# RWKV chunks: decay sums in level 0, values turned in level 2, constants' products out, a small reciprocal in the close

### What does this kernel compute?

```python
h = rms_norm(x, norm_mix_g); z = h @ w_in
# RWKV-7 head group, z (T, cols), 8 heads of 64
z = z + (token_shift(z) - z) * mu
r, k, v, w_lo, a_lo, g_lo = _split(z, RWKV_COLS)
w = jnp.exp(-jnp.exp(-jax.nn.softplus(-(w0 + jnp.tanh(w_lo) @ w2)) - 0.5))
a = jax.nn.sigmoid(a0 + a_lo @ a2)
g = jax.nn.sigmoid(g_lo) @ g2
kk = (k * k_k); kk = kk / max(norm(kk), 1e-12)
k = k * (1.0 + (a - 1.0) * k_a)
# per token: S = S*w + (S a_)b_^T + v k^T ; y = S r    with a_ = -kk, b_ = kk*a
y = rwkv7_scan(r, w, k, v, -kk, kk * a)
y = (y - mean) * lax.rsqrt(var + RWKV_LN_EPS) * ln_g + ln_b
y = (y + sum(r * k * r_k) * v) * g
# then: x + [o_gla, y] @ w_out, cross-attention into mem, SwiGLU FFN, final rms_norm
```

### Which lines change?

In the preparation of chunk c+2 the sums of the decays and their exponentials move from level 1 and 2 into level 0, and the turn of the values and its copy from level 1 into level 2. The products of constants in the chunk loop and at the end of the close go. The small tiles `mid` and `last` are held for four chunks. In the close the variances become one column per head, the square root and the reciprocal run on 8 columns, and the result is spread by a copy and a product with the identity. In the first stage the loads, the roundings and the order of the first rows move, and chunk 1's sums stand behind tile v3 instead of in its middle. Two memory sums and, in the last two chunks, a memory product move behind what they stood in front of.

```diff
--- before.py
+++ after.py
@@ -265,12 +265,11 @@
                     sp.dma_start(tok[:, c, :], rows[c]).then_inc(x_landed[c], 16)
-                    if c == 5:
-                        sp.dma_start(k.con[:, P:], k.sources[0][:, P:]).then_inc(k.others_loaded, 16)
-                    if c == 2:
+                    if c == 3:
                         load_w(0)
...
                         load_w(1)
+                sp.dma_start(k.con[:, P:], k.sources[0][:, P:]).then_inc(k.others_loaded, 16)
                 load_w(2)
@@ -418,7 +417,7 @@
                         keys.logits(1)
-                    elif at == amid("v3"):
+                    elif at == end_of("v3"):
                         keys.cumsum(1)
@@ -469,11 +468,11 @@
                 pe.wait_ge(k.loaded, 32)
-                for c in range(6):
+                for c in range(5):
                     turn_rows(c)
...
                 products(0, 0)
-                for c in range(6, NC):
+                for c in range(5, NC):
                     turn_rows(c)
@@ -677,11 +676,11 @@
                 for c in range(0, NC, 2):
+                    if c == 2:
+                        rest_w(0)
                     pool.wait_ge(rounded, c + 1)
...
                                             ALU.subtract).then_inc(even_split, 1)
-                    if c == 2:
-                        rest_w(0)
                     if c == 4:
@@ -856,9 +855,12 @@
                 gain(1)
-                for c in range(1, NC - 1, 2):
+                gain(2)
+                rest_h(1)
+                gain(3)
+                for c in range(3, NC - 1, 2):
+                    rest_h(c)
                     gain(c + 1)
-                    rest_h(c)
                     gain(c + 2)
@@ -919,8 +921,8 @@
 
-PREP_PE = ("key_norms", "decay_logits", "rate_logits", "gates", "turn_v", "cumsum", "bonus", "turn_a", "turn_b", "turn_k")
-PREP_ACT = ("key_roots", "loras", "decays", "rates", "gates", "keep_v", "down", "ends", "up", "bonus", "keep_a", "keep_b",
+PREP_PE = ("key_norms", "decay_logits", "rate_logits", "gates", "cumsum", "turn_v", "bonus", "turn_a", "turn_b", "turn_k")
+PREP_ACT = ("key_roots", "loras", "decays", "rates", "gates", "down", "ends", "up", "keep_v", "bonus", "keep_a", "keep_b",
             "keep_k")
@@ -935,9 +937,9 @@
 FIN_DVE = ("keep_h", "entered", "state_sum", "state")
-CLOSE_PE = ("means", "variances")
+CLOSE_PE = ("means", "variances", "inv_stds")
 CLOSE_ACT = ("centred_sq", "roots")
-CLOSE_DVE = ("bonus_v", "with_bias", "bonus_gated", "gates_gained", "centred", "gained", "inv_std", "normed", "written")
+CLOSE_DVE = ("bonus_v", "with_bias", "bonus_gated", "gates_gained", "centred", "gained", "inv_std", "inv_wide", "normed", "written")
 
@@ -1186,7 +1188,7 @@
 
-HELD = 3
+HELD, ENDS_HELD = 3, 4
 
@@ -1264,7 +1266,7 @@
         self.outer = shared.cut("outer")(BLOCK * BLOCK, slice(0, P // BLOCK * RH)).rearrange("p (s t) -> p s t", t=BLOCK)
-        self.mid, self.last = ([sb(f"{n}{u}", [P, RT]) for u in range(HELD)] for n in ("mid", "last"))
+        self.mid, self.last = ([sb(f"{n}{u}", [P, RT]) for u in range(ENDS_HELD)] for n in ("mid", "last"))
 
@@ -1368,6 +1370,10 @@
 
+def inv_std(t):
+    return t.yroot[:, 0, 0:RH]
+
+
 def over_chunks(core):
@@ -1426,15 +1432,14 @@
         self.dve_prep(c, "rate_bias")
-        if c == LAST:
-            self.act_prep(c, "gates")
+        self.act_prep(c, "up")
         for f in range(RT):
...
         nc, pe, k, t, bank, mm = self.nc, self.pe, self.k, self.t, self.t.bank, self.nc.tensor.matmul
-        self.act_prep(c, "rates" if c in EARLY else "keep_v")
+        self.act_prep(c, "gates" if c == LAST else "rates")
         for f in range(RT):
@@ -1444,7 +1449,7 @@
             return
-        self.act_prep(c, "up")
+        self.act_prep(c, "keep_v")
         self.dve_prep(c, "bonus_rk")
@@ -1453,7 +1458,7 @@
             pe.wait_ge(t.gram_dve, at(GRAM_DVE, "gram2", c))
-        for n, x, last_read in ((7, t.ar[:, :, 0, :], "up"), (6, t.bt, "bonus" if c == LAST else "up"),
+        for n, x, last_read in ((7, t.ar[:, :, 0, :], "up"), (6, t.bt, "bonus" if c == LAST else "up" if c in EARLY else "keep_v"),
                                 (turn_k_bank(c), t.kt, "up" if c == 1 else "keep_a")):
@@ -1521,8 +1526,6 @@
         keys.act_prep(c, "keep_k")
-        if c:
-            pe.wait_ge(memory.by_dve, done_by(MEM_DVE, f"added{c - 1}_1"))
         p, px = t.p[c % HELD], t.px[c % 2]
@@ -1546,6 +1549,8 @@
         p, px = t.p[c % HELD], t.px[c % 2]
+        if c:
+            pe.wait_ge(memory.by_dve, done_by(MEM_DVE, f"added{c - 1}_1"))
         pe.wait_ge(t.fin_act, at(FIN_ACT, "keep_w", c))
@@ -1594,14 +1599,18 @@
         pe.wait_ge(t.close_act, at(CLOSE_ACT, "centred_sq", c))
-        mm(bank[:, 7, :], const["pair_ones"], flat2(t.ysq[:, :, :]), start=True, stop=True).then_inc(t.close_pe, 1)
+        for f in range(RT):
+            ins = mm(bank[:, 7, 2 * f:2 * f + 2], t.ysq[:, f, :], const["pair_ones"][:, 0:P:RN], start=True, stop=True)
+        ins.then_inc(t.close_pe, 1)
         gla_rows.product(pe, bank[:, 4, :], 0, (3,))
-        gla_rows.product(pe, bank[:, 5, :], 1, range(4))
+        gla_rows.product(pe, bank[:, 5, :], 1, (0,))
+        pe.wait_ge(t.close_dve, at(CLOSE_DVE, "inv_wide", c))
+        for f in range(RT):
+            ins = mm(bank[:, 6, f * P:(f + 1) * P], t.ysq[:, f, :], const["ident"], start=True, stop=True)
+        ins.then_inc(t.close_pe, 1)
+        gla_rows.product(pe, bank[:, 5, :], 1, (1, 2, 3))
         for e in range(2):
             memory.product(pe, LAST, 1, e)
-        for _ in range(4):
-            mm(bank[:, 0, :], const["ident"], k.idle, start=True, stop=True)
-
 
@@ -1659,8 +1668,6 @@
             elif lv == 1:
-                if nxt is not None:
-                    keys.turn_v(nxt)
                 if c:
@@ -1668,6 +1675,8 @@
             else:
+                if nxt is not None:
+                    keys.turn_v(nxt)
                 if c:
@@ -1688,20 +1697,19 @@
                     keys.gates(nxt)
-                elif lv == 1:
                     keys.cumsum(nxt)
...
             pe.wait_ge(t.fin_dve, at(FIN_DVE, "state_sum", prev))
-        if c:
+        if c and nxt is not None:
             memory.product(pe, c - 1, 1, 1)
...
         chunk_h(c)
+        if nxt is None:
+            memory.product(pe, c - 1, 1, 1)
         if c == 0:
...
             memory.norm_tensor(pe, 0)
-        elif nxt is not None:
-            mm(bank[:, 1, :], const["ident"], k.idle, start=True, stop=True)
         if nxt is not None:
@@ -1762,14 +1770,14 @@
         self.pe_prep(c, "cumsum")
-        if c >= HELD:
-            act.wait_ge(t.fin_dve, at(FIN_DVE, "state", c - HELD))
+        if c >= ENDS_HELD:
+            act.wait_ge(t.fin_dve, at(FIN_DVE, "state", c - ENDS_HELD))
         cum = bank[:, 6:8, 0:2 * CUM].rearrange("p b (f t) -> p b f t", t=CUM)
...
         self.done(fn(by_bank(t.bt[:, :, :]), cum[:, :, :, 1:P + 1], ACT.Exp, scale=-1.0))
-        fn(pairs(t.mid[c % HELD][:, :]), cum[:, :, :, 0], ACT.Exp, scale=-1.0)
-        self.done(fn(pairs(t.last[c % HELD][:, :]), cum[:, :, :, P], ACT.Exp))
+        fn(pairs(t.mid[c % ENDS_HELD][:, :]), cum[:, :, :, 0], ACT.Exp, scale=-1.0)
+        self.done(fn(pairs(t.last[c % ENDS_HELD][:, :]), cum[:, :, :, P], ACT.Exp))
         if c == LAST:
@@ -1833,7 +1841,7 @@
         act.wait_ge(t.close_pe, at(CLOSE_PE, "variances", c))
-        fn(t.yroot[:, :, :], t.flat(7), ACT.Sqrt, scale=1.0 / RN, bias=k.eps[:, 2:3]).then_inc(t.close_act, 1)
+        fn(inv_std(t), bank[:, 7, 0:RH], ACT.Sqrt, scale=1.0 / RN, bias=k.eps[:, 2:3]).then_inc(t.close_act, 1)
 
@@ -1871,12 +1879,11 @@
                     keys.gates(nxt)
+                    keys.decays(nxt)
             elif lv == 1:
...
                     memory.round_w(act, c - 1, 1)
-                if nxt is not None:
-                    keys.keep_v(nxt)
                 if c == 0:
@@ -1885,7 +1892,7 @@
                 if nxt is not None:
-                    keys.decays(nxt)
+                    keys.keep_v(nxt)
         if c == 0:
@@ -2081,9 +2088,11 @@
         dve.wait_ge(t.close_act, at(CLOSE_ACT, "roots", c))
-        recip(t.yroot[:, :, :], t.yroot[:, :, :]).then_inc(t.close_dve, 1)
+        recip(inv_std(t), inv_std(t)).then_inc(t.close_dve, 1)
         own_close("inv_std")
-        tt(y, y, t.yroot[:, :, :], ALU.mult).then_inc(t.close_dve, 1)
+        nc.vector.tensor_copy(t.ysq[:, :, :].rearrange("p f (e n) -> p (f e) n", n=RN), wide(inv_std(t), RN)).then_inc(t.close_dve, 1)
+        dve.wait_ge(t.close_pe, at(CLOSE_PE, "inv_stds", c))
+        tt(y, y, t.flat(6), ALU.mult).then_inc(t.close_dve, 1)
         own_close("normed")
@@ -2096,14 +2105,14 @@
             dve.wait_ge(t.fin_dve, at(FIN_DVE, "state", c - 1))
-        tt(t.entry[:, :, :], t.state[:, :, :], wide(t.mid[c % HELD][:, :], RN), ALU.mult).then_inc(t.fin_dve, 1)
```

(13 more changed lines are left out.)

### What did one profiled run look like?

The page is one execution under the profiler, slowest core; times in us unless marked ns, Lnnn a source line. Parts: engine busy times, 40 slices in busy tenths (PEclk is TensorE's granted clock), DMA queues, the critical chain, the costliest instruction groups (busy, mean ns, idle before and its releaser), DMA issues. The chain is left out here.

```text
span 692.8 us, 14614 instructions; the slowest of 8 cores (688.7 to 692.8 us)
## 1 busy us (share of the span) xinstructions
PE 639.0 (92%) x6262; PEld 532.6 (77%) x6262; DVE 429.6 (62%) x553; ACT 359.4 (52%) x514; POOL 188.5 (27%) x326
## 2 busy tenths in 40 slices
PE   4999999999999886999999999999988899999994
PEld 4676899878787775798887978888856576888883
DVE  3533554152564867787778788644567456877774
ACT  3816544242553558657567664333455456766662
POOL 2541207512141835272535717060000000000000
PEclk9899999999999999899999999999799898888898
DMA  8533102401012026200041023013179926899920
GB/s 254 179 93 64 42 31 100 144 32 61 31 61 70 1 70 198 70 11 10 11 131 14 10 49 96 10 30 104 61 214 327 345 88 228 291 340 345 330 101 31
DMA packets 32466, 81.03 MB, mean 117 GB/s; under 512 B 18673, under 2 KB 19858, under 8 KB 25618
## 3 DMA queue, kind: packets, MB, share of 16 engines
q1 hardware_dynamic: 32402, 80.10, 36.5%
HBM read 78.52 MB, written 1.57 MB: 116 GB/s over the span
## 5 line engine op out<-in xcount | busy, mean ns | idle before, releaser
L2607 DVE TENSOR_TENSOR tail_w_lo<-ring,tail_w_hi 128x2048 fp32r<-128x2048 f32 x43 | 98.2, 2292 | 29.6 <-ACT tail_w_hi L2525 29.6
L676 POOL TENSOR_TENSOR proj_w_lo<-proj_w,proj_w_hi 128x512 fp32r<-128x512 f32 x52 | 68.4, 1340 | 137.4 <-ACT proj_w_hi L507 137.2
L455 PE MATMUL banks<-proj_h_hi,proj_w_hi 128*128 128x512 f32 (+3 forms) x296 | 105.4, 356 | 0.1
L455 PE MATMUL banks<-proj_h_hi,proj_w_lo 128*128 128x512 f32 (+3 forms) x296 | 102.2, 345 | 0.0
L455 PE MATMUL banks<-proj_h_lo,proj_w_hi 128*128 128x512 f32 (+3 forms) x296 | 102.1, 345 | 0.0
L2525 ACT CAST tail_w_hi<-ring 128x2048 fp32r<-128x2048 f32 x43 | 81.8, 1909 | 32.3 <-PE banks L2405 22.9
L1916 POOL TENSOR_TENSOR shared<-shared 64x14 f32<-64x14 f32 (+6 forms) x112 | 39.2, 350 | 110.0 <-DMA shared<-raw_blocks 101.9
L507 ACT CAST proj_w_hi<-proj_w 128x512 fp32r<-128x512 f32 (+1 forms) x54 | 30.1, 605 | 70.5 <-PE banks L455 68.2
L455 PEld LDWEIGHTS banks<-proj_h_hi,proj_w_hi 128*128 128x128 f32 x296 | 56.5, 191 | 10.4 <-issue 3.4
L455 PEld LDWEIGHTS banks<-proj_h_hi,proj_w_lo 128*128 128x128 f32 x296 | 56.4, 190 | 7.4
L455 PEld LDWEIGHTS banks<-proj_h_lo,proj_w_hi 128*128 128x128 f32 x296 | 56.6, 191 | 6.4 <-issue 0.2
(11 more groups left out here) (418 smaller groups left out, 1494.1 us busy)
## 6 DMA issues: line engine op xcount, KB each, us to landing
ring<-in_units SPq DMA_DIRECT2D x53, 1024.0 KB, 8.7
proj_w<-in_w_in SPq DMA_DIRECT2D x27, 512.0 KB, 3.3
z_rwkv<-in_x SPq DMA_DIRECT2D x8, 512.0 KB, 11.1
mem_early_tok<-in_mem SPq DMA_DIRECT2D x2, 512.0 KB, 5.8
consts<-in_consts SPq DMA_DIRECT2D x1, 514.0 KB, 14.0
raw_blocks<-consts SPq DMA_DIRECT2D x8, 64.0 KB, 2.4
shared<-raw_blocks SPq DMA_DIRECT2D x8, 64.0 KB, 2.2
solved_blocks<-shared SPq DMA_DIRECT2D x8, 64.0 KB, 1.9
```

What stands on the lines that cost most here:

```text
L455: mm = nc.tensor.matmul(bank[:, u, h, 0:width], a[:, u, kt, :], b[:, kt, cols], start=(kt == 0 and m == 0), stop=(kt == KD - 1 and m == 2))
L676: nc.gpsimd.tensor_tensor(rest, w[:, n % RAW, ks, some], w_hi[:, n % 2, ks, some].bitcast(F32), ALU.subtract).then_inc(w_split, 1)
L2607: tt(w_lo[:, u, :], ring.unit(dve, n, UNIT)[:, 0, :], w_hi[:, u, :].bitcast(F32), ALU.subtract).then_inc(w_split, 1)
```

### What were the times without the change?

| | before |
|---|---|
| median of three runs | 698.87 us (698.36 to 699.52) |
| the profiled execution | 694.7 us, span of its slowest core 692.8 us |
| TensorE busy | 639.0 us (92%) |
| VectorE busy | 429.6 us (62%) |
| ScalarE busy | 359.4 us (52%) |
| 370 to 395 us, in the core loop | TensorE busy 24.48 of 25, VectorE 20.55, ScalarE 15.94, granted clock 1.00 |
| 500 to 515 us, the close | TensorE busy 13.49 of 15, granted clock 1.00 |
| the last two sums on VectorE in the close | 510.26 to 511.00 us |
| 515 to 530 us, first weights of the tail | TensorE busy 11.10 of 15, granted clock 0.89 |

### What was predicted before the run?

TensorE was taken to bound the kernel, busy 24.48 of 25 us in one core stretch. The terms 4.0 + 3.0 + 1.0 + 2.5 + 0.5 - 1.0 gave 10.0 us, shaded to 8.4: 690.5 us, range 687.0 to 695.0.

### Did it help?

The kernel now needs 2.4% more time.

The changed kernel took 713.61 us (median of 4 runs, 713.4 to 716.38) against 698.62 us before: a ratio of 1.0235, 95% interval 1.0212 to 1.0257. It is 15 us slower; 690.5 us, 8 us faster, had been forecast.

What follows compares the result with a forecast made beforehand.

Steps and rivals of the forecast that it cites:

- puts no memory sum in front, and is done about 1 us sooner: Chunk loop: with sums and exponentials in level 0, VectorE waits 0.77 us less for ScalarE and finishes its decays sooner.
- the way to the other side: Without fillers TensorE's clock falls and level 1 gains waits, 2 us in each of six chunks: about 701 us; slower 0.04.
- The fillers' 4.0 us: Chunk loop: the constants' product before the key turns goes from five chunks, 0.8 us kept in each, 4.0 us saved.
- The first rows: First stage: first products can start 1.2 us sooner, but one row more is turned behind them; 0.5 us saved.
- Chunk 1's sums: Before the loop: put behind v3 they lose a 2.18 us wait, but later decays delay the key turns; 1.0 us net.
- The first core: Chunk 0: VectorE's 2.96 us wait for the exponentials, and TensorE's wait for VectorE behind it, go; 3.0 us saved.
- The close: Constants' products go and the reciprocal falls from 3.35 us to some tenths, so the stage ends 2.5 us sooner.
- the 1.0 us that the forecast took off for chunk 7's sums and for level 2: Loss: chunk 7's sums wait for the gates' copy, and level 2's joins follow level 1 with nothing between; 1.0 us.

### Why was the prediction wrong?

The forecast was 8 us faster; the kernel became 15 us slower.

**The main cause is one line on VectorE.** The change moves the memory sum (`memory.add(c - 1, 0)`) behind the three decay products. The chunk product on TensorE (`chunk_h`, 32 small matmuls) writes the bank that this sum reads, and waited for it 10.8 us in five chunks on the slowest core, up to 2.7 us at a time. With that move alone made in the kernel before, the time on the second chip rose by 2.7% (ratio 1.0267, 1.0215 to 1.032), from about 687 to 705 us; with it alone undone in the change, the ratio to before fell from 1.0335 (1.0198 to 1.0472) to 1.0129 (1.0012 to 1.0247). The step that failed is the one that counted it as a gain, that VectorE "puts no memory sum in front, and is done about 1 us sooner". The key turns were looked at, which wait for the decays; the chunk product in front of them, which waits for the sum, was not. Its wait stands in the code of `chunk_h`, and the trace before showed it starting at 398.21, while the decays ended at 400.33: the 2 us could be read off.

The Trainium skill, "PSUM — Partial Sum Buffer", section "Engine vs sequencer instructions", says that the queues of ScalarE, VectorE and GpSimd are strictly first in, first out. The trace agrees: the sum began at 384.27, as the last decay product ended, though the products it adds had ended at 379.5.

**The clock made it dearer.** Behind many of these waits TensorE ran at the lower of its two levels, 1.2 GHz: the chunk product then took 1.98 us instead of 1.15, and a pass of the loop 32.8 us at a granted clock of 0.95 instead of 29.95 at 1.00. It was not so each time: of the 40 waits on the eight cores of the changed kernel, 20 had a granted clock below 1.00 in the 4 us behind them. The prediction had such waits and falls only as the way to the other side, at 2 us in each of six chunks and 701 us in all, and put the waits at the join copies of level 1. On the slowest core five passes lost 2.6 to 5.9 us each; the place was wrong, as TensorE waited for no join copy in these passes. A chance of 0.04 for slower was far too small.

The Trainium skill, "TensorE: Matmul & The Clock Gate", section "What's actually happening", has the half clock as the state of an idle array. By that rule a wait can cost more than itself, and the trace agrees, with 0.83 us more for the chunk product behind a wait of 2.54 us. Work alone did not always bring the clock back, though: with the sum put back, one core stood at a granted clock of 0.50 for 25 us with TensorE busy 24.99 us of them, and there the measurement decides.

**The fillers' 4.0 us were not there.** The forecast was that the constants' product in front of the key turns hides no wait any more, since VectorE's decays end about 1 us sooner. (A filler is one of the constants' products.) With the sum put back, the place of the filler held a wait of 0.86 us for the last decay product, and the passes took 30.1 to 31.1 us on the quietest core, not less than the 29.6 to 30.6 before. In that pass VectorE no longer waited for ScalarE (1.15 us before), but the last decay product still ended 1.97 us behind the start of the chunk product, before the change 2.41, and the chunk product itself came 0.55 us later into the pass. VectorE, not ScalarE, now sets that end: three of its products ran beside GpSimd's masks and took 1.1 us each instead of 0.7, before the change two. A filler that stands over such a wait costs nothing. Putting them back into the change gave 1.0405 against 1.0335, no gain either.

**The first rows: +0.5 us forecast, 3 to 4.6 us lost.** The forecast looked at the first products, which were to start 1.2 us sooner; on the slowest core they began at 20.75 us, before at 20.69 on the same core, and on the other cores between 0.9 us sooner and 0.4 us later. They also took 6.0 us instead of 4.5, behind 3.97 us in which TensorE had idled, as more of them ran slowly (0.63 us each, later 0.39). What counted besides was the row that was no longer turned ahead of them. Row 5's turn now stands behind those products, so VectorE, done with row 4 at 21.78, idled 6.04 us and had rows 5, 6 and 7 still to do; before, it had only rows 6 and 7 left at that point and idled 4.18 us. The diagonal of the norms began at 38.53 us instead of 33.93 on the same core, and on the second chip at 36.7 to 38.4 us in the change, 34.0 to 35.0 once the first rows were put back.

**Chunk 1's sums: 1.0 us forecast, nothing gained.** Their 2.18 us wait went, but from chunk 0's grams to the loop's first product it was 36.6 us on core 2 (221.93 to 258.58) against 36.5 us (217.06 to 253.51). The decays behind v3 gave it all back: the turns of the keys waited 2.12 us for the last decay product and then took 2.82 us instead of 1.50, at half clock. The forecast had named this delay and put it too low.

**The first core: 3.0 us forecast, and right in kind.** VectorE's wait of 2.96 us went and TensorE's behind it fell from 4.3 to 1.5 us; the pass from chunk 1's to chunk 2's grams shrank from 30.2 to 26.3 us on core 0, where the clock stayed up, but only from 30.1 to 29.2 us on core 2. There TensorE came to the grams of chunk 2 ahead of GpSimd's masks, and waited 2.54 us for the copy behind them.

**The close: 2.5 us forecast, 1.1 us found** (14.06 to 12.98 us, the same on all eight cores). The small reciprocal (3.35 to 0.20 us) and the end without fillers worked, but TensorE has the turn of the result (1.16 us) and a wait of 0.71 us for its copy in its own queue, and the memory products that end the stage stand behind both. Of the 1.0 us that the forecast took off for chunk 7's sums and for level 2, the sums' wait for the gates' copy was 0.7 us on the slowest core; level 2's part was not measured by itself.

**A cause that the prediction did not have: GpSimd's masks and a long stretch at half clock.** On three of the eight cores, the slowest among them, TensorE stood at half clock for 14 to 17 us in the first full pass, which took 35.7 to 35.8 us instead of 33.6. The stretch begins right behind the shortened first core. On the slowest core TensorE waits there at the grams of chunk 2 for ScalarE's copies (2.54 us), and ScalarE 4.23 us for GpSimd's masks. On these three cores TensorE's waits at this place add up to 2.9 to 3.6 us, on the other five to 1.2 us. In the kernel before, and in it with only the sum moved, they are 1.2 us on all cores and no such stretch follows; there the clock falls earlier, for 3.4 to 6.8 us, behind the wait of some 4.3 us in the first core.

**What stays open.** With sum and rows both back the kernel is still 0.9% (0.49 to 1.31%) slower than before. Five of its cores then spent 17 to 27 us around the first full pass at half clock (35.07 us at a granted clock of 0.81 against 31.05 at 1.00); 8.1 of the 10.8 us by which its slowest core comes later to the tail than its fastest are there by the end of that pass. Its fastest core, 678.8 us, is no faster than the fastest cores of the kernel before on that chip (677.7 to 681.5 us), so the gains of the rest are small. The removed fillers of the loop do not open the stretch: with them put back into the change, four cores still had it. That the shorter first core opens it, by bringing TensorE to the grams ahead of the masks, is argued from the waits and not shown; a long wait is not enough for it (one core waited 3.2 us there and was at half clock for 3.4 us only). Level 0's exponentials and chunk 1's sums were not put back alone either, and which part of the 0.9% is owed to the missing fillers is open too.

### What carries over to other kernels?

Before an instruction is moved back in an engine's queue, list everything that waits for it, also by way of a shared bank, and read from the trace when each of these would have started; the price is the difference. A filler (a product of constants that only keeps TensorE busy) over a real wait costs nothing, so its removal is worth only what the waited-for engine gains. A stage that is shortened reaches the next one sooner: look which engine off the path, here GpSimd, is then not ready. A reordering of one row's steps is costed to the last row, not to the first product.

### What did the runs show that was not expected?

- In the changed kernel VectorE's products with two inputs slowed from 0.69 us to between 1.04 and 1.20 us while GpSimd made its four masks, which ran from 378.70 to 383.20:

```profile
378.51 0.69 DVE L2009 TENSOR_TENSOR shared<-shared,params 128x512 f32<-128x512 f32 x1
```

```profile
378.70 4.50 POOL L1941 TENSOR_TENSOR shared<-shared,consts 128x256 f32<-128x256 f32 x4
```

  The next four products on VectorE, from 379.24 to 383.75, are the slow ones; this one, begun before the masks, kept its 0.69. In the kernel before, two were slowed in the same way (1.10 and 1.22 us, with the masks from 395.10 to 399.18), so this is not new with the change. The Trainium skill, "SBUF — State Buffer", section "Who interferes with whom", says that a VectorE instruction with two SBUF inputs contends with a GpSimd instruction that reads SBUF; the trace agrees, 1.10 against 0.69 us.
- A half-clock stretch can be long: 25 us at a granted clock of 0.50 with TensorE busy 24.99 us of them, on one core, while another core of the same run had none and did the same pass in 31.1 instead of 39.2 us. A small change of timing can thus move the slowest core by more than the change itself.
